# State space groups turned one slot later, their scaling behind the subtraction, and one SiLU for the last four channel tiles

### What does this kernel compute?

```python
xbc = jax.nn.silu(causal_depthwise_conv(xbc, conv_w, conv_b))   # 4096 channels: x, B, C
y = ssd_chunked(xh, dt, a, bm, cm)                              # 8 groups of 4 heads
y = y + d_skip.astype(f32).reshape(SSM_GROUPS, HEADS_PER_GROUP)[:, :, None] * xh
yg = y.reshape(b_, s_, SSM_GROUPS, -1) * jax.nn.silu(z.astype(f32)).reshape(b_, s_, SSM_GROUPS, -1)
yg = yg * lax.rsqrt(jnp.mean(yg * yg, axis=-1, keepdims=True) + EPS)   # norm of each group
y_ssm = (yg.reshape(b_, s_, D_SSM) * ssm_norm_w.astype(f32)).astype(u.dtype)
...
y_mix = jnp.concatenate([y_ssm, y_att], axis=-1)
return jnp.einsum('bse,ed->bsd', y_mix, w_out)
```

### What was edited?

The scaling of a group (p + 3) moves from ahead of that slot's subtraction to behind it, into the slot's hook. The turns of groups 0 to 3, 6 and 7 move to one slot later; those of groups 4 and 5 stay. The SiLUs of channel tiles 28, 29 and of 30, 31, in slots 4 and 8 of `o_att`, become one over four tiles in slot 8.

```diff
--- before.py
+++ after.py
@@ -156,10 +156,10 @@
 SUMS_AT = 18
 
 TAPS_AT = [UC * (i + 1) + j for i in range(8) for j in ((1, 2, 3, 6) if i == 7 else (0, 1, 2, 3))]
-SILU_AT = [UC * (i + 1) + j for i in range(8) for j in ((4, 8) if i == 7 else (2, 4))]
-
-SCAN_AT = [(-3, 2, 6), (1, 6, 10), (5, 10, 14), (9, 14, 18), (12, 17, 25), (16, 21, 27), (20, 25, 29),
-           (24, 29, 33)]
+SILU_AT = [UC * (i + 1) + j for i in range(8) for j in ((8,) if i == 7 else (2, 4))]
+
+SCAN_AT = [(-3, 2, 7), (1, 6, 11), (5, 10, 15), (9, 14, 19), (12, 17, 25), (16, 21, 27), (20, 25, 30),
+           (24, 29, 34)]
 
 
 def head_no(kind, l, h):
@@ -900,7 +900,7 @@
 
             def scan_score(g):
                 b_g, c_g = xbc[:, 16 + g, :], xbc[:, 24 + g, :]
-                pe.wait_ge(silued, 2 * (6 + g // 4) + g % 4 // 2 + 1)
+                pe.wait_ge(silued, 15 if g >= 4 else 13 + g // 2)
                 if g < 2:
                     pe.wait_ge(xs_copied, 8)
                 else:
@@ -1335,9 +1335,10 @@
                 if slot in SILU_AT:
 
                     n = SILU_AT.index(slot)
-                    act.wait_ge(tapped, 2 * n + 2)
-                    t2 = xbc[:, 2 * n:2 * n + 2, :]
-                    act.activation(t2, t2, ACT.Silu).then_inc(silued, 1)
+                    end = 2 * n + 2 if slot < 8 * UC else 32
+                    act.wait_ge(tapped, end)
+                    tiles = xbc[:, 2 * n:end, :]
+                    act.activation(tiles, tiles, ACT.Silu).then_inc(silued, 1)
                 if slot in XS_AT:
                     i = XS_AT.index(slot)
                     act.wait_ge(xs_turned, i + 1)
@@ -2018,6 +2019,12 @@
                     zg = z[:, :, g * HPG * HD:(g + 1) * HPG * HD]
                     if slot == turn_at:
                         turn_lo("ssm", g, 2, ssm_col)
+                    if slot == apply_at + 3:
+                        have_power()
+                        for t in range(T):
+                            ins = dve.tensor_scalar(zg[:, t, :], ybs[g % 2][:, t, :], stat[:, 30 + t:31 + t], None,
+                                                    ALU.mult)
+                        ins.then_inc(scan_out, 1)
                     if slot == apply_at + 2:
                         dve.wait_ge(y_squared, g + 1)
                         mean(stat[:, 28:30], HPG * HD)
@@ -2046,16 +2053,6 @@
                         dve.tensor_tensor(c_m[:, S:S + P], pa[:, b, S:S + P], tri[:, :],
                                           ALU.mult).then_inc(cb_out, 1)
 
-            def scan_pre(slot):
-                for g, (_, apply_at, _) in enumerate(SCAN_AT):
-                    if slot == apply_at + 3:
-                        zg = z[:, :, g * HPG * HD:(g + 1) * HPG * HD]
-                        have_power()
-                        for t in range(T):
-                            ins = dve.tensor_scalar(zg[:, t, :], ybs[g % 2][:, t, :], stat[:, 30 + t:31 + t], None,
-                                                    ALU.mult)
-                        ins.then_inc(scan_out, 1)
-
             for i in range(7):
                 unit(("conv", i), conv_out, lambda j: conv_slot(UC * i + j))
 
@@ -2071,7 +2068,7 @@
 
             for i in range(4):
                 unit(("o_att", i), rows_out(mix[:, 1, i * UNIT:(i + 1) * UNIT]),
-                     lambda j: o_att_slot(UC * i + j), pre=lambda j: scan_pre(UC * i + j))
+                     lambda j: o_att_slot(UC * i + j))
 
             def gain_mix(dst, i):
                 c = slice(i * UNIT, (i + 1) * UNIT)
@@ -2081,8 +2078,7 @@
 
             for i in range(3):
                 if i == 0:
-                    unit(("o_ssm", i), add_out(mix, i), lambda j: scan_slot(4 * UC + j),
-                         pre=lambda j: scan_pre(4 * UC + j))
+                    unit(("o_ssm", i), add_out(mix, i), lambda j: scan_slot(4 * UC + j))
                     dve.wait_ge(ld_gain, 32)
                 else:
                     unit(("o_ssm", i), add_out(mix, i))
```

### Where does the old version spend its time?

How to read it: one execution, slowest core, us unless ns; L and a number is a source line. 1 busy time by engine, 2 the same in 40 slices (tenths; PEclk the granted TensorE clock), 3 DMA queues, 4 the chain that set the end, 5 groups by cost and what they waited for, 6 DMA issues and landing times.

```text
span 2437.3 us, 32553 instructions
## 1 busy us (share of the span) xinstructions
PE 2402.5 (99%) x13026; PEld 2067.0 (85%) x13026; DVE 1520.2 (62%) x2237; ACT 1172.5 (48%) x1725; POOL 72.7 (3%) x93
## 2 busy tenths in 40 slices
PE   8999999999999999999999999999999999999997
PEld 7888888888888888888889998887888888888886
DVE  5555776655567576554556778665665665666657
ACT  4444564544456454444445447753544444444443
POOL 0000000000000000000000002410000000000000
PEclk9999999999999999999999999999999999999999
DMA  8666554666655466666555665456566666665664
GB/s 269 197 194 180 154 159 134 178 190 191 193 152 152 133 191 189 189 189 193 163 143 161 179 182 181 156 182 190 164 195 189 187 193 189 190 190 187 192 189 137
DMA packets 254355, 436.67 MB, mean 179 GB/s; under 512 B 28388, under 2 KB 53476, under 8 KB 253693
## 3 DMA queue, kind: packets, MB, share of 16 engines
q1 hardware_dynamic: 250080, 420.86, 57.7%
q0 software_dynamic: 2288, 10.94, 1.4%
q10 hardware_dynamic: 1836, 2.80, 0.3%
HBM read 432.40 MB, written 4.24 MB: 179 GB/s over the span
## 4 chain that ended last, share of the span: by engine, by line
PE 95%; DVE 2%; ACT 1%; issue 1%; DMA 1%; POOL 0%; SPq 0%; ACTq 0%; DVEq 0%
PE ps L496 19%; PE ps L517 17%; PE ps L519 17%; PE ps L518 17%; PE ps L498 10%; PE ps L473 3%; PE ps L475 3%; PE ps L474 3%; PE ps L548 1%; PE ps L566 1%; DMA raw<-in_w_in 1%; ACT w_hi L1009 1%; DVE w_lo L1490 0%; PE ps L653 0%; PE ps L654 0%
## 5 line engine op out<-in xcount | busy, mean ns | idle before, releaser
L1490 DVE TENSOR_TENSOR w_lo<-raw,w_hi 128x1024 fp32r<-128x1024 f32 (+1 forms) x801 | 978.8, 1224 | 842.0 <-ACT w_hi L1009 841.4
L1009 ACT CAST w_hi<-raw 128x1024 fp32r<-128x1024 f32 (+1 forms) x801 | 836.5, 1047 | 1050.8 <-PE ps L519 516.0
L517 PE MATMUL ps<-w_hi,a 128*128 128x512 f32 x1840 | 733.4, 399 | 0.0
L496 PE MATMUL ps<-a,w_hi 128*128 128x512 f32 x2048 | 726.8, 399 | 5.3 <-DVE a L1545 5.2
L519 PE MATMUL ps<-w_hi,a 128*128 128x512 f32 x1840 | 718.6, 391 | 0.0
L518 PE MATMUL ps<-w_lo,a 128*128 128x512 f32 x1840 | 717.7, 390 | 0.0
L498 PE MATMUL ps<-a,w_lo 128*128 128x256 f32 x2048 | 576.3, 281 | 0.0
L496 PEld LDWEIGHTS ps<-a,w_hi 128*128 128x128 f32 x2048 | 386.4, 189 | 99.7 <-DVE a L1545 6.8
L519 PEld LDWEIGHTS ps<-w_hi,a 128*128 128x128 f32 x1840 | 345.9, 188 | 74.2
L517 PEld LDWEIGHTS ps<-w_hi,a 128*128 128x128 f32 x1840 | 346.3, 188 | 73.1 <-issue 4.0
L518 PEld LDWEIGHTS ps<-w_lo,a 128*128 128x128 f32 x1840 | 346.5, 188 | 68.6
(11 more groups left out here) (217 smaller groups left out, 1408.8 us busy)
## 6 DMA issues: line engine op xcount, KB each, us to landing
raw<-in_w_in SPq DMA_DIRECT2D x384, 512.0 KB
raw<-in_w_out SPq DMA_DIRECT2D x128, 512.0 KB
raw<-in_w_up SPq DMA_DIRECT2D x128, 512.0 KB
raw<-in_w_down SPq DMA_DIRECT2D x128, 512.0 KB
raw<-in_w_ukv SPq DMA_DIRECT2D x32, 256.0 KB
raw<-in_w_uq SPq DMA_DIRECT2D x24, 256.0 KB
arena<-sums_scratch POOLq DMA_DIRECT2D x16, 256.0 KB, 4.3
arena<-in_rows_c POOLq DMA_DIRECT2D x3, 1024.0 KB, 6.3
```

Source lines behind the costliest of these rows:

```text
L496: pe.matmul(bank(key, f), wh, a[:, tiles[k], :, :].rearrange("p i s -> p (i s)"), start=k == 0, stop=False, skip_group_check=True)
L517: pe.matmul(o, ah, wh, start=k == 0, stop=False)
L1009: act.copy(w_hi[:, s, 0:size[c]], raw[:, s, 0:size[c]]).then_inc(rounded, 1)
L1490: dve.tensor_tensor(w_lo[:, s, 0:size[c]], raw[:, s, 0:size[c]], w_hi[:, s, 0:size[c]].bitcast(F32), ALU.subtract).then_inc(split, 1)
```

### How fast was the old version?

| what | value |
|---|---|
| time, median of 3 (lowest, highest) | 2438.82 us (2437.05, 2441.1) |
| profiled execution: its time, span | 2438.83 us, 2437.3 us |
| granted clock over the span | 0.994 |
| TensorE busy, share of the last chain | 2402.5 us (99%), 95% |
| VectorE, ScalarE, GpSimd busy | 1520.2, 1172.5, 72.7 us |
| TensorE's longest waits: the first inputs; the MLP's first turns | 6.5 us; 4.4 us |
| TensorE busy and clock, 1510 to 1520 us | 8.97 of 10 us, 1.00 |
| TensorE busy and clock, 1520 to 1530 us | 7.46 of 10 us, 0.95 |
| TensorE busy and clock, 1530 to 1535 us | 5.00 of 5 us, 0.50 |
| TensorE busy and clock, 1535 to 1540 us | 5.00 of 5 us, 0.58 |
| TensorE busy and clock, 1550 to 1600 us | 50.0 of 50 us, 1.00 |
| last two SiLUs of the channels (128x512) | 0.63 and 0.64 us, a table load of 1.28 us ahead of each |
| GpSimd's power for a group, its scaling on VectorE (two) | 2.15 us, 0.61 us |

### What was predicted before the run?

TensorE, busy 99% of the span, was taken to bound the kernel. Its waits of 3.8 us less 0.8, and 5.0 us of clock, summed to 8 us gained: 2430.8 us predicted, range 2428 to 2436.5.

### What happened to the run time?

The edit hardly moved the run time (-0.33%).

The kernel after takes 2430.13 us (median of 6 runs, 2428.83 to 2434.17), and the kernel before 2439.05 us in 6 runs (2437.05 to 2441.1): ratio 0.9967, 95% interval 0.9957 to 0.9977. The profiled execution took 2430.03 us, with a span of 2428.5 us where the span before was 2437.3: 8.8 us less.

What follows compares the result with a forecast made beforehand.

Steps and rivals of the forecast that it cites:

- The scaling on VectorE leaves TensorE's path once the turn is a slot later: State space part, TensorE's waits of 1.26 and 2.54 us ahead of turns: a later turn gives the scaling a chunk of slack.
- What is left is a wait for the masked decays, 0.8 us: State space part, later turn's slot: TensorE's next group product still waits 0.8 us for the masked decays from VectorE.
- The low clock costs 5.0 us: TensorE's matmuls right behind the 2.54 us wait: running at 1.2 GHz loses 2.5 + 2.5 = 5.0 us.
- The clock will not fall, since a wait of 1.26 us ahead of it left it at 1.00: TensorE, state space part: the 0.8 us wait left should not bring the low clock, as 1.26 us had not.
- The sum, 8 us: Whole kernel: 3.8 us of TensorE's waits less 0.8, and 5.0 of clock, make 8 us gained.
- The named way to a slower kernel: Longer SiLU and moved turns delay masked decays 2.5 us in two slots; clock falls twice, 2444 us; slower given 0.04.

### Why was the prediction right?

The main cause: the change took 3.8 us of waits from TensorE in the state space part and, with them, the fall of its clock behind the longest wait, 5.0 us in the profiled execution. Together they are 8.8 of the 8.9 us by which the stretch from the first scores to the MLP's first turn got shorter, from 225.6 to 216.7 us. With a wait of 2.57 us alone put back into the changed kernel (it had 0.59 us there), the median rose from 2430.13 to 2437.65 us (2439.05 before the change), and the granted clock was again 0.50 from 1530 to 1535 us.

- **The scaling on VectorE leaves TensorE's path once the turn is a slot later.** Right. The waits of 1.26 and 2.54 us ahead of the transposes are gone. Two small ones of 0.3 us in later slots, which the sum left out, went too. With the turns alone put back, and the scaling still behind the subtraction, the kernel took 2443.45 us.
- **What is left is a wait for the masked decays, 0.8 us.** Right in kind, a little large: 0.59 us. ScalarE was rid of one return to the exponential's table, 1.28 us, and its SiLU grew by 0.43 us, 0.85 us in sum; between the two kernels with the late turns, with two SiLUs and with one, the wait went from 1.58 to 0.59 us, by 0.99. The Trainium skill (ScalarE: Activation LUTs, section "What ACT_TABLE_LOAD costs") gives about 1283 ns for such a load, and the trace agrees, 1.28 us. The Trainium skill adds a drain of about 1380 ns for each switch. No row here shows it: in the kernel after, the load starts at 1521.19, right behind the cast that ends at 1521.17, and the SiLU at 1522.48, right behind the load, so the price here is 1.28 us.
- **The low clock costs 5.0 us.** Right for the profiled execution: that stretch less its waits was 221.1 us before and 216.1 after. It is not a fixed price, though. In 26 further runs the kernel before took 2434.57 to 2442.64 us, at mean clocks from 0.997 to 0.994.
- **The clock will not fall, since a wait of 1.26 us ahead of it left it at 1.00.** The outcome was right and the reason weak. The clock stayed at 1.00 behind 0.59 us. But with the later turns and the two SiLUs of before a wait of 1.58 us was enough for the fall, and 3.2 us were lost. With the one SiLU and the early turns it held behind 1.55 us in the execution profiled. That the wait came out at 0.59 us, well below the 1.26 us that the step leaned on, kept this reason from being put to the test. A forecast of 1.5 us for the wait that is left, instead of 0.8, would have come out some 4 us too low by this step. The Trainium skill (TensorE: Matmul & The Clock Gate, section "What's actually happening") calls the number of matmuls at the low level, at a kernel's start, run-variable for one and the same kernel. No run here looks at the start, but the low clock in the middle of the program does not have one fixed length either: behind the same wait of 1.58 us two kernels lost 3.2 and 1.5 us.
- **The sum, 8 us.** The span shrank by 8.8 us and the median by 8.9. The terms: waits 3.8 us for 3.0 (0.6 us are the two small ones, 0.2 the smaller wait that is left), and clock 5.0 for 5.0.
- **The named way to a slower kernel**, ScalarE held up by the longer SiLU and the moved turns, did not come, but it was there in small. The turn's casts on ScalarE (0.83 us) do stand in front of the exponential now. With the two SiLUs of before, the masked decays ended 1.25 us behind the chunk's matmuls with early turns, and with late ones the product waited 1.58 us for them: some 0.3 us more. The one SiLU took off three times that.

Of the three parts, the place of the scaling is worth nothing by itself: put back ahead of the subtraction in the changed kernel it gave 2430.69 us. It matters only while the turns are early: there, with one SiLU, the scaling ahead gave 2434.59 us and behind 2443.45. The later turns alone (with the scaling) gave 2435.33 us and the one SiLU alone 2434.59 us, about half of the gain each. Each leaves a wait of some 1.6 us in slot 10, and only both together bring it to 0.6.

### What carries over to other kernels?

Where TensorE is busy 99% of the span, look behind every wait of over a microsecond for the granted clock (in these profiles it stayed at 1.00 behind 1.26 us and fell behind 1.58 and 2.5 us): the matmuls that follow at the low level can cost more than the wait. When two engines' delays end close together ahead of one wait, taking either away only uncovers the other, so list what else the same slot needs before you price the move. Table loads on an engine at half load count where that engine has no gap ahead of the wait.

### What did the runs show that was not expected?

- The same kernel seems to have runs with and without a fall of the clock (inferred from the mean clock, as only one run of each has a profile). With the turns put back, ten runs of one kernel lay at 2436 to 2437, 2443 to 2445 and 2448 to 2449 us, with mean clocks of 0.997, 0.993 to 0.994, and 0.992. A single profile of such a kernel says little of its median.
- The length of the wait alone does not decide: behind 1.98 us (turns put back) the profiled execution stayed at 1.00, and behind 1.58 us two others fell. What else decides it stays open.
- In the kernels before and after the change alike, the clock also fell around the MLP's first wait, 4.4 us: 0.50 from 1705 to 1710 us before and 0.51 from 1700 to 1705 after. The change does not touch that place, so this fall remains.
- Multiplying 128x1536 by a constant on VectorE took 0.98 us, where the masking of the same size, with a second tensor, took 1.76 us.
